# Where a shared affine step is applied: on the rows before they are scattered, or on the token tiles of each expert

## Chip, cores and metric

One Trainium2 chip, one of its cores. The metric is the time of one execution in device microseconds; the median of three runs stands for the kernel.

## What is computed

A two-layer diffusion backbone over 512 latent tokens of width 1024, with 256 context tokens; all in fp32. What matters here is the last sub-layer, a mixture of eight SwiGLU experts of which each token takes two:

```python
sh1, sc1, g1, sh2, sc2, g2 = jnp.split((silu_c @ w_mod[i] + b_mod[i])[:, None, :], 6, axis=-1)
...
x = layer_norm(DEEPNORM_ALPHA * x + g1 * mix, ln_g[i, 0], ln_b[i, 0])
h = x * (1 + sc2) + sh2
...
y_all = moe_swiglu(tokens, moe_router[fi], moe_w1[fi], moe_w3[fi], moe_w2[fi])   # top 2 of 8 experts
...
x = layer_norm(DEEPNORM_ALPHA * x + g2 * ff, ln_g[i, 1], ln_b[i, 1])
```

With n the plain normalised row (mean 0, variance 1), the experts' input is h = n * a + b and the residual is ALPHA * x = n * c + d, where a, b, c, d are vectors over the 1024 features. They lie in COEF[:, 3, 0..3, :], feature by partition, as columns of eight blocks of 128.

## The kernel before

Every matmul of weights is done as three matmuls of halves (`three`, L1998 to L2000): high weight by high activation, low weight by high, high weight by low. ACT makes the high part of each weight unit (`high`, L1030), VectorE (DVE) the low part (`low_part`, L1533), which also frees the raw buffer, and the sync engine (SP) then loads the next unit into it (L756). Each engine has its own program, and its order is written by hand; semaphores connect them.

After the last unit of the short convolution (`co`) the normalised rows are turned from feature-major (XZ) to token-major. TensorE's `rows(i)` transposes 128 tokens into two PSUM banks, ACT scales them by RSTD and SHIFTS into XR (L1145); XR holds n. TensorE's `spread` (L2330) broadcasts a coefficient vector over 128 partitions in PSUM, and DVE's `affine_tile` forms HT = XR * a + b (L1738, L1739, L1748, L1769). GpSimd (POOL) scatters HT by an indirect DMA, twice per 128 tokens, into `dispatched_x` in memory (L855), waits for all eight scatters, and loads the 256 rows of expert 0 into XG (L874). Meanwhile DVE works out the routing numbers, and then, with two more spreads, turns XR in place into the residual n * c + d (`xr_ready`). A fifth spread and ACT copy (L1230) put the gate row g2 into memory for the last stage (`row_d`).

HT lies in the same memory as the low parts of units 2 and 3 (LOB), so DVE splits those two only after the scatter.

Then the experts run, one after another, in seven groups each. A group has six weight units: 0 and 1 for the first half of up (`up_first`), 2 and 3 for the second (`up_second`), 4 and 5 for down. An expert with up to 128 tokens works on one tile of rows; one with few more adds a "piece" of 32 or 64 rows, multiplied straight from the raw weights in RAW (L2379, L2455), and raw buffers are then reloaded only after the piece has read them; one with more works on two tiles. In this run expert 0, 3, 4, 5 and 7 have one tile, 1 and 6 a tile and a piece, 2 two tiles.

Before an expert, its rows in XG are turned to feature-major by `token_tiles(i)`, four tiles of two feature blocks: TensorE transposes into a PSUM bank (L2369), ACT copies to XTH, the high part (L1167), and a narrow part to XTF for the piece (L1168), and DVE subtracts for XTL, the low part (L1832). `up_first` takes the tiles in that order and waits for each XTL in its first pass over the features. For expert 0 TensorE waits ahead of them for the load, XR's residual form and the gate row. For the others the tiles sit in the last group of the expert before: on ACT and DVE three of them behind the second `hidden` (the turned hidden tile), then unit 3's high part on ACT (unit 2's low part on DVE), the fourth tile, the result's copy out of PSUM (`result`, to YS), and only then ACT's high part of unit 4 and DVE's low part of unit 3. POOL loads the next expert's rows into XG as soon as the transposes are done, then stores the result.

Of the kernel before, what the change touches and what calls it, by code (L numbers as in the profile page):

```python
# [25 lines left out]
P = 128  # L26
# [110 lines left out]
NO_KIND = 4  # L137


def program(nc, small, xT_in, ctxT_in, rope, maskin, rconst, lnrow, w_mod, w_pre, w_moe, out):  # L140
    with ExitStack() as ctx:
# [7 lines left out]
        def put(name, shape, dt, at=None):  # L149
# [83 lines left out]
        HT = put("ht", [P, 4, D], F32, o_al)  # L233
# [76 lines left out]
        ROW = put("g2_row", [1, D], F32, r2 + 68608)  # L310
# [4 lines left out]
        row_d = nc.dram_tensor("g2_row_kept", [1, D], F32).ap()  # L315
# [32 lines left out]
        wra_ready, wsum_ready, spread_full, ht_ready = map(sem, (  # L348
            "router_scaled", "router_sums", "affine_rows_full", "ht_ready"))
# [10 lines left out]
        row_ready, row_out, xr_ready, g2_in = map(sem, ("g2_row_ready", "g2_row_out", "residual_rows", "g2_in"))  # L360
# [60 lines left out]
        XT_ORDER = (0, 1, 3, 2)  # L421

# [12 lines left out]
        def arrived_rows(i, over):  # L435

            return (YS[:, 0, :], YS[:, 1, :]) if i == over == 0 else (YG[i][0][:], YG[i][1][:])

# [265 lines left out]
        def _(sp):  # L704
# [73 lines left out]
            def last_rows(n):  # L778
                sp.dma_start(G2R[:], row_d[0:1, :].partition_broadcast(P)).then_inc(g2_in, 16)
# [3 lines left out]
            sp.wait_ge(row_out, 16)  # L783
            sp.wait_ge(xt_full, 4 * NE)
# [22 lines left out]
        def _(pool):  # L807
# [72 lines left out]
            with pool.Fori(0, NE - 1) as e:  # L880
                pool.wait_ge(xt_full, e * 4 + 4)
# [31 lines left out]
        def _(act):  # L913
# [229 lines left out]
            for i in range(4):  # L1143
                act.wait_ge(tr_full, i + 1)
                act.activation(XR[:, i, :].rearrange("p (b n) -> p b n", b=2), PS[:, 2 + 2 * (i % 2):4 + 2 * (i % 2), :],  # L1145
                               ACT.Identity, bias=SHIFTS[:, i:i + 1], scale=RSTD[:, i:i + 1]).then_inc(tr_free, 1)
            act.wait_ge(gate_in, 1)
# [15 lines left out]
            def token_tiles(i):  # L1163
# [62 lines left out]
            turn_e["xt"] = 4  # L1226
            for j in (2, 3, 4):
                high(j)
            act.wait_ge(spread_full, 5)
            act.activation(ROW[:].rearrange("p (b n) -> p b n", b=2), PS[0:1, 2:4, :], ACT.Copy).then_inc(row_ready, 1)  # L1230
            act.wait_ge(row_ready, 1)
            act.dma_start(row_d, ROW[:]).then_inc(row_out, 16)
# [3 lines left out]
            act.wait_ge(row_out, 16)  # L1236
# [38 lines left out]
        def _(dve):  # L1275
# [458 lines left out]
            def affine_tile(dst, i, first, second):  # L1734

                src = XR[:, i, :].rearrange("p (b n) -> p b n", b=2)
                d = dst[:, i, :].rearrange("p (b n) -> p b n", b=2)
                step(dve.tensor_tensor(d, src, PS[:, first:first + 2, :], ALU.mult))  # L1738
                return dve.tensor_tensor(d, d, PS[:, second:second + 2, :], ALU.add)  # L1739

            def row_tile(i):
                dve.wait_ge(tr_free, i + 1)
                affine_tile(HT, i, 0, 6).then_inc(ht_ready, 1)

            first_row = HT[:, 0, :].rearrange("p (b n) -> p b n", b=2)
            dve.wait_ge(tr_free, 1)
            dve.wait_ge(spread_full, 1)
            dve.tensor_tensor(first_row, XR[:, 0, :].rearrange("p (b n) -> p b n", b=2), PS[:, 0:2, :], ALU.mult)  # L1748
# [19 lines left out]
            dve.wait_ge(spread_full, 2)  # L1768
            dve.tensor_tensor(first_row, first_row, PS[:, 6:8, :], ALU.add).then_inc(ht_ready, 1)  # L1769
            for i in range(1, 4):  # L1770
                row_tile(i)
# [56 lines left out]
            def token_tiles(i):  # L1828
# [3 lines left out]
                dve.tensor_tensor(XTL[:, 2 * q:2 * q + 2, :].rearrange("p k n -> p (k n)"), PS[:, q, :],  # L1832
                                  XTH[:, 2 * q:2 * q + 2, :].rearrange("p k n -> p (k n)").bitcast(F32),
# [91 lines left out]
            with t.loop(dve, NE - 1, turn_e) as e:  # L1925
# [9 lines left out]
            with dve.If(n_over > 0):  # L1935
# [4 lines left out]
                step(dve.tensor_scalar(DF[:], DF[:], float(N_ROWS - 1), None, ALU.subtract))  # L1940
                step(dve.tensor_tensor(DF[:], DF[:], over, ALU.mult))
                step(dve.tensor_scalar(DF[:], DF[:], float(N_ROWS - 1), None, ALU.add))
# [50 lines left out]
        def _(pe):  # L1993
# [321 lines left out]
            def rows(i):  # L2315
                if i < 2:
# [366 lines left out]
```

## Time and profile before

| | us |
|---|---|
| median of 3 runs | 2208.92 (2208.74 to 2209.15) |
| the profiled execution | 2208.28 |
| its span, first to last instruction | 2206.7 |
| TensorE matmul busy | 2129.4 (96%) |
| VectorE busy | 1529.2 (69%) |
| ScalarE busy | 1138.8 (52%) |
| mean granted TensorE clock | 0.985 |

Times in the rows are microseconds from the start of the span. Busy shares are means over stages with different limits, and matmuls are pipelined, so their ends overlap the next start; the start of a row is the surer number. PE is TensorE, ACT ScalarE, POOL GpSimd.

### The profile page before, as it was taken

What the parts mean: (1) busy time and instruction counts of PE and PEld (TensorE: products, weight loads), DVE (VectorE), ACT (ScalarE), POOL (GpSimd) and SP (SyncE); (2) the same over time, 40 slices, a digit from 0 to 9 for tenths busy, and PEclk for the clock granted to TensorE, in tenths of its full rate; (3) what the DMA queues carried; (4) which work ended last, traced back from release to release, by engine and by line L of the source; (5) the groups of instructions that cost most, each with busy time, mean ns of one, the idle gap of its engine ahead of it and who ended that gap; (6) DMA issues with size and microseconds to landing.
All of it is one profiled execution on the core that took longest, in us unless ns stands there. A gap on an engine that the chain in (4) does not pass through costs nothing.

```text
span 2206.7 us, 33590 instructions
## 1 busy us (share of the span) xinstructions
PE 2129.4 (96%) x12100; PEld 1701.9 (77%) x12101; DVE 1529.2 (69%) x1415; ACT 1138.8 (52%) x1290; POOL 375.4 (17%) x249
## 2 busy tenths in 40 slices
PE   6999999999999999789999999999999999999997
PEld 4866688888887988678777788888888887666785
DVE  3467766666577544689766644459999997555898
ACT  4136635222223522367655534348788876544685
POOL 0030005999991000100000000000000000000101
PEclk8999999999999999899999999999999999999998
DMA  8573023555443222499676755549999997555994
GB/s 325 205 282 129 1 99 115 191 186 199 162 177 133 77 94 77 154 356 371 264 277 267 301 196 189 197 174 401 372 382 371 381 380 291 233 215 207 378 378 170
DMA packets 78020, 516.40 MB, mean 234 GB/s; under 512 B 8961, under 2 KB 9089, under 8 KB 20866
## 3 DMA queue, kind: packets, MB, share of 16 engines
q1 hardware_dynamic: 61488, 442.98, 52.2%
q0 software_dynamic: 16464, 72.50, 8.8%
q8 instruction: 46, 0.75, 0.1%
q14 instruction: 20, 0.16, 0.0%
q10 hardware_dynamic: 2, 0.00, 0.0%
HBM read 482.94 MB, written 32.51 MB: 234 GB/s over the span
## 4 chain that ended last, share of the span: by engine, by line
PE 89%; DVE 6%; ACT 2%; issue 2%; DMA 1%; SPq 0%; DVEq 0%; ACTq 0%
PE ps L1998 26%; PE ps L2000 25%; PE ps L1999 25%; PE ps L2379 3%; PE ps L2455 2%; PE ps L2445 1%; PE ps L614 1%; PE ps L647 1%; PE ps L658 1%; DVE lo L1285 1%; PE ps L2057 1%; DVE fl L1589 1%; PE ps L2176 1%; DMA raw_pair<-w_mod 1%; DVE nrm L578 0%
## 5 line engine op out<-in xcount | busy, mean ns | idle before, releaser
L1998 PE MATMUL ps<-ah,hi 128*128 128x512 f32 (+1 forms) x768 | 285.6, 372 | 5.7 <-DVE al L1450 2.4
L1999 PE MATMUL ps<-al,hi 128*128 128x512 f32 (+1 forms) x768 | 283.8, 370 | 0.0
L2000 PE MATMUL ps<-ah,lo 128*128 128x512 f32 (+1 forms) x768 | 283.7, 369 | 0.0
L1533 DVE TENSOR_TENSOR lo<-raw,hi 128x2048 fp32r<-128x2048 f32 x112 | 255.8, 2284 | 0.0
L1533 DVE TENSOR_TENSOR lob<-raw_pair,hib 128x2048 fp32r<-128x2048 f32 x112 | 251.7, 2283 | 0.4 <-ACT hib L1030 0.4
L1533 DVE TENSOR_TENSOR loa<-raw_pair,hia 128x2048 fp32r<-128x2048 f32 x112 | 251.1, 2283 | 1.1 <-ACT hia L1030 1.1
L1285 DVE TENSOR_TENSOR lo<-raw_pair,hi 128x2048 fp32r<-128x2048 f32 x59 | 193.2, 3278 | 78.5 <-ACT hi L919 76.2
L1030 ACT ACTIVATE hia<-raw_pair 128x2048 fp32r<-128x2048 f32 x112 | 214.3, 1914 | 51.2 <-DMA raw_pair<-w_moe 51.1
L1030 ACT ACTIVATE hi<-raw 128x2048 fp32r<-128x2048 f32 x112 | 214.7, 1917 | 10.7 <-DMA raw<-w_moe 10.7
L1030 ACT ACTIVATE hib<-raw_pair 128x2048 fp32r<-128x2048 f32 x112 | 214.8, 1919 | 3.4 <-DMA raw_pair<-w_moe 3.4
L1998 PE MATMUL ps<-hia,xth 128*128 128x512 f32 x504 | 203.6, 404 | 2.1 <-issue 2.1
L1998 PE MATMUL ps<-hib,xth 128*128 128x512 f32 x504 | 202.4, 402 | 2.2 <-issue 2.2
L1998 PE MATMUL ps<-hi,hh 128*128 128x512 f32 x504 | 201.4, 400 | 2.9 <-DVE hl L1825 2.9
L1155 ACT ACTIVATE se<-ps 128x512 f32<-128x512 f32 x112 | 66.9, 598 | 257.4 <-PE ps L2000 257.4
L1999 PE MATMUL ps<-lob,xth 128*128 128x512 f32 x504 | 196.6, 390 | 1.0 <-issue 1.0
L1999 PE MATMUL ps<-lo,hh 128*128 128x512 f32 x504 | 197.4, 392 | 0.0
L2000 PE MATMUL ps<-hi,hl 128*128 128x512 f32 x504 | 197.2, 391 | 0.0
L2000 PE MATMUL ps<-hia,xtl 128*128 128x512 f32 x504 | 197.1, 391 | 0.0
L2000 PE MATMUL ps<-hib,xtl 128*128 128x512 f32 x504 | 196.9, 391 | 0.0
L1999 PE MATMUL ps<-loa,xth 128*128 128x512 f32 x504 | 196.8, 390 | 0.0
L1821 DVE TENSOR_TENSOR he<-se,ps 128x512 f32<-128x512 f32 x112 | 77.0, 687 | 170.1 <-ACT se L1155 170.0
L867 POOL DMA_DIRECT2D expert_y<-ys x7 | 5.1, 722 | 1042.6 <-DVE ys L1839 1042.6
(336 smaller groups left out, 4062.4 us busy)
## 6 DMA issues: line engine op xcount, KB each, us to landing
raw_pair<-w_moe SPq DMA_DIRECT2D x224, 1024.0 KB, 6.6
raw<-w_moe SPq DMA_DIRECT2D x112, 1024.0 KB, 6.6
raw_pair<-w_pre SPq DMA_DIRECT2D x59, 1024.0 KB, 4.8
raw_pair<-w_mod SPq DMA_DIRECT2D x20, 1024.0 KB, 7.1
raw_pair<-w_mod POOLq DMA_DIRECT2D x14, 1024.0 KB, 5.1
rawm<-w_mod POOLq DMA_DIRECT2D x14, 1024.0 KB, 5.1
dispatched_x<-zt POOLq DMA_DIRECT2D x22, 512.0 KB, 10.8
xg<-dispatched_x POOLq DMA_DIRECT2D x8, 1024.0 KB, 11.4
```

Of the source, the lines that this page charges most:

```text
L614: return pe.matmul(PSF[:, at:at + BLK * n], Q[rows_, j, b * BLK:(b + 1) * BLK], keys[rows_], start=True, stop=True, skip_group_check=True)
L647: ins = pe.transpose(PSF[:, 3072 + (i - a) * BLK:3072 + (i - a + 1) * BLK], PR[2 * (p % 2) + f][:, c * BLK:(c + 1) * BLK], ident)
L1030: act.activation(HI_OF[j], raw8(r), ACT.Copy).then_inc(hi_ready[h], 1)
L1155: act.activation(SE[:], up_view(q, 0), ACT.Silu).then_inc(se_ready, 1)
L1285: dve.tensor_tensor(LO[h][:], RAW[r][:], HI[h][:].bitcast(F32), ALU.subtract).then_inc(raw_used[r], 1)
L1533: dve.tensor_tensor(LO_OF[j], raw8(r), HI_OF[j].bitcast(F32), ALU.subtract).then_inc(raw_used[r], 1)
L1821: dve.tensor_tensor(HE[:], SE[:], up_view(q, 1), ALU.mult).then_inc(he_ready, 1)
L1998: pe.matmul(outp, wh, ah, start=first, stop=False, skip_group_check=True)
L1999: pe.matmul(outp, wh, al, start=False, stop=False, skip_group_check=True)
L2000: return pe.matmul(outp, wl, ah, start=False, stop=last, skip_group_check=True)
L2379: ins = pe.matmul(outs[m * j:m * (j + 1), :, 0:wide], XTF[:, k, 0:m], RAWU[q][:, :, k, wide * j:wide * (j + 1)], start=(k == 0), stop=(k = ...
L2455: ins = pe.matmul(PS[m * c:m * (c + 1), 6, 0:wide], HF[:, k, 0:m], w[:, k, wide * c:wide * (c + 1)], start=False, stop=True, skip_group_ch ...
```

## The change

What is scattered is the plain row n, straight from XR; HT and DVE's two passes for it go. The affine n * a + b is applied later, per expert: in feature-major form a and b are one number per partition, so ACT's `token_tiles` applies them while it takes the turned tile out of PSUM, in two passes per tile (one per feature block), and writes the result over the part of XG that was turned. XTH, XTF and XTL are then made from that copy. The residual n * c + d is no longer formed before the experts: c, d and the gate row are turned to rows by two small transposes and stored to memory; in expert 2 (`SCALED_AT`) POOL loads c and d, spread over the partitions, into XG's place (NEWC), and DVE scales one XR tile behind each of four groups. XG is reloaded only after XTL is made, and in expert 2 after XR is scaled. DVE splits units 2 and 3 before the token tiles. TensorE's `rows` take four different bank pairs. Expert 0's rows still go through memory.

```diff
-            for i in range(4):
-                pool.wait_ge(ht_ready, i + 1)
+                pool.wait_ge(tr_free, i + 1)
...
-                                            HT[:, i, :], None).then_inc(scattered, 16)
+                                            XR[:, i, :], None).then_inc(scattered, 16)
...
-            with pool.Fori(0, NE - 1) as e:
-                pool.wait_ge(xt_full, e * 4 + 4)
+            with pool.Fori(0, SCALED_AT) as e:
+                pool.wait_ge(xtl_ready, e * 4 + 4)
                 next_rows(e)
                 store(e, e + 1, True)
+            pool.wait_ge(row_out, 32)
+            pool.wait_ge(xtl_ready, SCALED_AT * 4 + 4)
+            pool.dma_start(NEWC[:], kept(0, 2).rearrange("p o (a n) -> p (o a) n", a=2)).then_inc(coef_in, 16)
+            pool.wait_ge(xr_ready, 4)
+            next_rows(SCALED_AT)
+            store(SCALED_AT, SCALED_AT + 1, True)
+            with pool.Fori(SCALED_AT + 1, NE - 1) as e:
+                pool.wait_ge(xtl_ready, e * 4 + 4)
...
+            act.wait_ge(rows_turned, 1)
+            act.activation(COEF_ROWS[:], PS[0:2 * KD, 4, 0:P], ACT.Copy)
+            act.activation(G2_ROWS[:], PS[0:KD, 4, P:2 * P], ACT.Copy).then_inc(row_ready, 1)
+            act.wait_ge(row_ready, 1)
+            act.dma_start(row_d[0:2 * KD, :], COEF_ROWS[:]).then_inc(row_out, 16)
+            act.dma_start(row_d[2 * KD:3 * KD, :], G2_ROWS[:]).then_inc(row_out, 16)
...
                 act.wait_ge(xt_full, t.n("xt"))
-                act.activation(XTH[:, 2 * q:2 * q + 2, :].rearrange("p k n -> p (k n)"), PS[:, q, :], ACT.Copy)
-                act.activation(XTF[:, 2 * q:2 * q + 2, :],
-                               PS[:, q, :].rearrange("p (k n) -> p k n", k=2)[:, :, P:P + PIECE_MAX],
+                for k in (2 * q, 2 * q + 1):
+                    ins = act.activation(scaled_tile(q)[:, k % 2, :], PS[:, q, (k % 2) * CAP:(k % 2 + 1) * CAP],
+                                         ACT.Identity, bias=COEF[:, 3, 1, k:k + 1], scale=COEF[:, 3, 0, k:k + 1])
+                ins.then_inc(xtm_ready, 1)
+                act.wait_ge(xtm_ready, t.n("xtm"))
+                act.activation(XTH[:, 2 * q:2 * q + 2, :], scaled_tile(q), ACT.Copy)
+                act.activation(XTF[:, 2 * q:2 * q + 2, :], scaled_tile(q)[:, :, P:P + PIECE_MAX],
                                ACT.Copy).then_inc(xth_ready, 1)
...
-            dve.wait_ge(spread_full, 4)
-            for i in range(4):
-                ins = affine_tile(XR, i, 0, 6)
-            ins.then_inc(xr_ready, 1)
...
+            low_part(2)
+            low_part(3)
             for i in range(4):
                 token_tiles(i)
+
+            def residual_rows(i):
+                step(dve.tensor_tensor(XR[:, i, :], XR[:, i, :], NEWC[:, 0, :], ALU.mult))
+                dve.tensor_tensor(XR[:, i, :], XR[:, i, :], NEWC[:, 1, :], ALU.add).then_inc(xr_ready, 1)
+
+            with t.loop(dve, SCALED_AT, turn_e) as e:
+                with t.loop(dve, GROUPS - 1, turn):
+                    group()
+                group(e + 1)
+            group()
             dve.wait_ge(scattered, 16 * 8)
-            low_part(2)
-            low_part(3)
+            dve.wait_ge(coef_in, 16)
+            for i in range(4):
+                residual_rows(i)
+                group()
...
+            pair(1)
             rows(0)
-            pair(0)
-            spread(0, COEF[:, 3, 0, :])
+            pair(2)
+            rows(1)
+            pe.wait_ge(shift_ready, 5)
+            rows(2)
             pe.wait_ge(tr_free, 1)
             pe.wait_ge(mask_ready, 1)
...
-            pe.wait_ge(ht_ready, 4)
-            spread(0, COEF[:, 3, 2, :])
-            spread(6, COEF[:, 3, 3, :])
-            pe.wait_ge(tr_free, 4)
-            spread(2, MOD[:, 0, 88:96])
+            pair(0)
+            rows(3)
+            pe.wait_ge(tr_free, 2)
+            pe.transpose(PS[0:2 * KD, 4, 0:P], COEF[:, 3, 2:4, :].rearrange("p a k -> p (a k)"), ident)
+            pe.transpose(PS[0:KD, 4, P:2 * P], MOD[:, 0, 88:96], ident).then_inc(rows_turned, 1)
...
                     pe.wait_ge(xg_in, 16)
-                    pe.wait_ge(xr_ready, 1)
-                    pe.wait_ge(row_ready, 1)
```

## Rows read from the trace of the kernel before

**Rows 1.** Page, chain that ended last: share of the span by engine

```profile
PE 89%; DVE 6%; ACT 2%; issue 2%; DMA 1%; SPq 0%; DVEq 0%; ACTq 0%
```

**Rows 2.** Timeline before expert 0: start, duration, instruction, count, idle before and releaser

```profile
915.36 1.21 DVE L1769 TENSOR_TENSOR ht<-ht,ps 128x1024 f32<-128x1024 f32 x1
...
939.18 1.22 DVE L1739 TENSOR_TENSOR xr<-xr,ps 128x1024 f32<-128x1024 f32 x1
...
917.47 1.07 POOL L855 DMA_INDIRECT dispatched_x<-ht,di  x1 [246.25 <-DVE ht L1769]
...
931.51 0.77 POOL L874 DMA_DIRECT2D xg<-dispatched_x  x1 [4.10 <-DMA dispatched_x<-ht,di]
...
940.68 3.65 PE L2369 MATMUL ps<-small,xg 128*128 128x128 f32 x16 [8.92 <-DVE xr L1739]
...
952.51 0.50 PE L1998 MATMUL ps<-hib,xth 128*128 128x512 f32 x1 [2.17 <-issue]
```

**Rows 3.** One line's instructions: L874, the load of expert 0's rows

```profile
DMA to landing us min/median/max: 5.7/5.7/5.7
```

**Rows 4.** Timeline at the change from expert 3 to 4, three engines

```profile
1601.44 0.60 ACT L1167 ACTIVATE xth<-ps 128x512 fp32r<-128x512 f32 x1
...
1603.35 1.99 ACT L1030 ACTIVATE hib<-raw_pair 128x2048 fp32r<-128x2048 f32 x1
...
1606.89 0.69 DVE L1832 TENSOR_TENSOR xtl<-ps,xth 128x512 fp32r<-128x512 f32 x1 [0.44 <-ACT xtf L1168]
...
1608.63 2.28 DVE L1533 TENSOR_TENSOR lob<-raw_pair,hib 128x2048 fp32r<-128x2048 f32 x1
...
1610.03 0.39 PE L1998 MATMUL ps<-hia,xth 128*128 128x512 f32 x1
...
1611.40 0.40 PE L1998 MATMUL ps<-hib,xth 128*128 128x512 f32 x1
```

**Rows 5.** ACT timeline of earlier stages, and its groups by form (last line)

```profile
326.66 0.60 ACT L997 ACTIVATE tmp<-xz,coef 128x256 f32<-128x256 f32 x1 [1.28 <-DVE xz L1432]
327.30 0.42 ACT L1000 ACTIVATE ah<-tmp 128x256 fp32r<-128x256 f32 x1
...
369.15 4.03 ACT L959 ACTIVATE xz<-xz,coef 128x256 f32<-128x256 f32 x8
...
L1036 ACT ACTIVATE fh<-tmp 128x512 f32 x18 | 11.4, 632 | 15.5 <-DVE tmp L1585 15.5
```

**Rows 6.** Busy per stretch: PE, PEld, DVE, ACT, POOL, PEclk, DMA share, GB/s

```profile
941.00:946.00 5.00, 5.00 (x22) 4.63 (x21) 2.92 (x5) 3.06 (x8) 0.73 (x1) 0.56 0.99 411
...
951.00:956.00 5.00, 3.49 (x16) 2.88 (x17) 2.98 (x3) 2.67 (x4) 0.00 (x0) 1.00 1.00 407
```

**Rows 7.** Timeline at four other changes: ACT's first tile, TensorE's critical matmul

```profile
1065.50 0.60 ACT L1167 ACTIVATE xth<-ps 128x512 fp32r<-128x512 f32 x1
...
1074.16 0.39 PE L1998 MATMUL ps<-hia,xth 128*128 128x512 f32 x1
...
1239.51 0.60 ACT L1167 ACTIVATE xth<-ps 128x512 fp32r<-128x512 f32 x1
...
1249.06 0.39 PE L1998 MATMUL ps<-hia,xth 128*128 128x512 f32 x1
...
1476.44 0.60 ACT L1167 ACTIVATE xth<-ps 128x512 fp32r<-128x512 f32 x1
...
1488.83 0.40 PE L1998 MATMUL ps<-hib,xth 128*128 128x512 f32 x1
...
2050.36 0.60 ACT L1167 ACTIVATE xth<-ps 128x512 fp32r<-128x512 f32 x1
...
2062.42 0.39 PE L1998 MATMUL ps<-hib,xth 128*128 128x512 f32 x1
```

**Rows 8.** Timeline of expert 2: DVE's wait in a group, and POOL after the store

```profile
1285.73 0.69 DVE L1821 TENSOR_TENSOR he<-se,ps 128x512 f32<-128x512 f32 x1 [5.66 <-ACT se L1155]
...
1260.79 0.73 POOL L878 DMA_DIRECT2D xg<-dispatched_x  x1 [8.13 <-issue]
```

More of the change, by code:

```diff
@@ L1225, in _ @@
             turn_e = times(turn, GROUPS)
[L1226 removed]
+            turn_e.update({"xt": 4, "xtm": 4})
             for j in (2, 3, 4):
                 high(j)
[L1229 to L1232, printed above, removed]
             act.wait_ge(back_ready, 1)
@@ L1831, in token_tiles @@
                 dve.wait_ge(xth_ready, t.n("xth"))
-                dve.tensor_tensor(XTL[:, 2 * q:2 * q + 2, :].rearrange("p k n -> p (k n)"), PS[:, q, :],
-                                  XTH[:, 2 * q:2 * q + 2, :].rearrange("p k n -> p (k n)").bitcast(F32),
+                dve.tensor_tensor(XTL[:, 2 * q:2 * q + 2, :], scaled_tile(q), XTH[:, 2 * q:2 * q + 2, :].bitcast(F32),
                                   ALU.subtract).then_inc(xtl_ready, 1)
@@ L1919, in _ @@
             dve.sem_inc(ys_b, 1)
+            low_part(2)
+            low_part(3)
             for i in range(4):
                 token_tiles(i)
-            dve.wait_ge(scattered, 16 * 8)
-            low_part(2)
-            low_part(3)
-            with t.loop(dve, NE - 1, turn_e) as e:
+            def residual_rows(i):
[6 more added lines that the diff above has]
+            group()
+            dve.wait_ge(scattered, 16 * 8)
+            dve.wait_ge(coef_in, 16)
+            for i in range(4):
+                residual_rows(i)
+                group()
+            with t.loop(dve, GROUPS - 6, turn):
+                group()
+            group(SCALED_AT + 1)
+            with t.loop(dve, NE - 2 - SCALED_AT, turn_e, SCALED_AT + 1) as e:
                 with t.loop(dve, GROUPS - 1, turn):
@@ L2315, in rows @@
             def rows(i):
-                if i < 2:
-                    pair(1 + i)
-                else:
-                    pe.wait_ge(tr_free, i - 1)
-                if i == 2:
-                    pe.wait_ge(dest_ready, 1)
                 for k in range(KD):
-                    ins = pe.transpose(PS[:, 2 + 2 * (i % 2) + k // 4, (k % 4) * P:(k % 4 + 1) * P],
+                    ins = pe.transpose(PS[:, ROW_BANKS[i] + k // 4, (k % 4) * P:(k % 4 + 1) * P],
                                        XZ[:, k, i * P:(i + 1) * P], ident)
                 ins.then_inc(tr_full, 1)
-            def spread(bank, col):
-                for k in range(KD):
-                    ins = pe.matmul(PS[:, bank + k // 4, (k % 4) * P:(k % 4 + 1) * P],
-                                    col[:, k:k + 1].to_broadcast([P, P]), ident, start=True, stop=True,
-                                    skip_group_check=True)
-                ins.then_inc(spread_full, 1)
+            pair(1)
             rows(0)
-            pair(0)
-            spread(0, COEF[:, 3, 0, :])
+            pair(2)
+            rows(1)
+            pe.wait_ge(shift_ready, 5)
+            rows(2)
             pe.wait_ge(tr_free, 1)
@@ L2347, in _ @@
             ins.then_inc(pos_full, 1)
-            pe.wait_ge(shift_ready, 5)
-            spread(6, COEF[:, 3, 1, :])
-            for i in range(1, 4):
-                rows(i)
-            pe.wait_ge(ht_ready, 4)
-            spread(0, COEF[:, 3, 2, :])
-            spread(6, COEF[:, 3, 3, :])
-            pe.wait_ge(tr_free, 4)
-            spread(2, MOD[:, 0, 88:96])
+            pair(0)
[3 more added lines that the diff above has]
+            pe.transpose(PS[0:KD, 4, P:2 * P], MOD[:, 0, 88:96], ident).then_inc(rows_turned, 1)
             def arrived(j):
```

52 lines of the change are left out of this document (23 added, 29 removed).

## Prediction

> **What bounds the kernel now.** I read the chain of waits first, by engine: nine tenths of the path that sets the end is TensorE [rows 1]. So the question for any edit is not how busy ScalarE (ACT) or VectorE (DVE) is, but at which places TensorE stands and who lets it go. Then I went through the timeline around the two places that the change touches.
>
> The first place is the start of expert 0. TensorE's rows of the token transposes (L2369) begin at 940.68 after 8.92 us of idle time that DVE's last affine row ended [rows 2]: DVE's eight passes over XR, 1.22 us for the last one shown. The rows of the expert, which the transposes read, had landed before that: their load was issued at 931.51 [rows 2] and took 5.7 us [rows 3], so they were there at 937.2. The load itself waited for the scatter, the scatter for the first HT row: DVE's add began at 915.36, right behind the copy of the destinations, ended at 916.57, and GpSimd (POOL) began 0.90 us later, at 917.47 [rows 2].
>
> The second place is each of the seven changes of expert, where the token tiles of the next expert are turned, copied and split in the last group of the old one. There the reader should see how little room there is [rows 4]: ACT takes the three first tiles from 1601.44 to 1603.35, 0.64 us each, then the high part of unit 3, then the fourth tile; DVE takes the low part of that tile at 1606.89 and the low part of unit 3 at 1608.63, which ends at 1610.91; TensorE needs the fourth tile at 1610.03 and unit 3's low part at 1611.40, and does not idle. Half a microsecond is the whole slack at the second of these.
>
> **The change part by part: the start.** The two HT passes before the first scatter go: the scatter can start when the destinations are there, about 915.4 + 0.9 = 916.3, 1.15 us earlier. Its eight issues and their transfers stay, so the load of expert 0's rows is issued at 930.36 and lands at 936.06. TensorE no longer waits for XR or the gate row, so this landing is what ends last; with 0.28 us from DVE's end (940.40) to TensorE's start, as before, the transposes begin at 936.34, 4.34 us earlier. The rest of what goes (spreads of coefficients on TensorE, DVE's HT and XR passes, 16 in all) ran in the shade of the scatter or is contained in that wait. What comes in their place, two small turns on TensorE, two copies and two small stores on ACT's queue, has from about 915 to 936 to finish; the low parts of units 2 and 3, now ahead of the tiles on DVE, lie in that stretch too.
>
> From there ACT sets the pace. **One tile on ACT** becomes two Identity passes with scale and bias (128x256), a wait of ACT on itself, the XTH copy, now from SBUF, and the XTF copy. The eight Identities of L959 take 4.03 us together, 0.49 apart; Identity followed by a waiting copy of its result is 0.64 from start to start (326.66 to 327.30); a 512-wide copy from SBUF takes 0.63, less 0.09 of overlap [rows 5]; XTF with the turn to the next tile I estimate at 0.16, the part of today's 0.64 that the wide copy leaves. Sum: 0.49 + 0.64 + 0.54 + 0.16 = 1.83. These Identities read SBUF and the new ones PSUM, where the plain copies are slightly shorter: I take 1.80, with 1.70 and 1.90 as ends.
>
> At the start: transposes 936.34, first tile turned and seen by ACT 1.2 later (a quarter of 3.65 and 0.28), ACT 1.93 to its XTF's end, DVE 0.04 + 0.69, 0.28 to TensorE: 940.5; then one tile per 1.80, the fourth at 945.9, and its six matmuls of 0.23 us (1610.03 to 1611.40 [rows 4]): up_first ends at 947.2. Before, it ended at 952.51 - 2.17 = 950.34 [rows 2]. **Gain 3.1 us**, less than the 4.34 because ACT now paces what the transposes paced. TensorE starts cold either way: 0.56 of the clock is granted from 941 to 946, nearly all of it at 1.2 GHz, and 1.00 from 951 [rows 6]. Were it to stay at 1.2 GHz through the four tiles, each would take 2.7 us in place of the 1.80, and the gain would be lost (-0.5). The 2.17 us gap that follows goes to "issue"; I leave it. If it was in truth the wait for unit 3's low part (which the old order had behind the tiles) it goes too, and the gain is 5.3. The Trainium skill ("Advanced Engine Details and Errata", ISA Cache) says that TensorE's code comes in blocks of 256 instructions of which only a few are held; by that rule a first pass through an expert's code pays for its loading, the gap stays, and the sum is the one with 3.1. The row's label speaks for that and does not settle it.
>
> **The change of expert.** Let T be ACT's first tile start. With 1.80 per tile, the high part of unit 3 starts at T + 5.4, the fourth tile 1.85 later, its XTF ends 1.93 after that, and DVE begins the low part of the tile 0.04 later: T + 9.2. It ends 0.69 later, and with 0.28 TensorE can use the tile at **T + 10.2**. Behind it on DVE's queue stand the YS copy and the low part of unit 3, which starts 1.74 later (1608.63 against 1606.89) and takes 2.28: TensorE can use unit 3 at **T + 13.5**. Nobody hides this: TensorE is full there [rows 4]. Against the moments at which TensorE now comes to them:
> - expert 3 to 4: T = 1601.44, unit 3 at 1614.9 against 1611.40: 3.5 us late [rows 4]; 4 to 5 is the same pattern: 3.5
> - 0 to 1: the next expert has a piece, whose load of unit 0 hangs on the end of up_first; fourth tile at 1075.7 against 1074.16: 1.6 [rows 7]; 5 to 6 the same pattern: 1.6
> - 1 to 2: the next expert has two tiles of rows, so unit 3 is not pressing; fourth tile at 1249.7 against 1249.06: 0.6 [rows 7]
> - 2 to 3: unit 3 at 1489.9 against 1488.83: 1.1 [rows 7]
> - 6 to 7: unit 3 at 2063.9 against 2062.42: 1.4 [rows 7]
>
> Sum **13.3 us**. The four tiles enter each place once, so 0.1 us per tile moves the sum by 7 x 0.4 = 2.8: 10.5 at 1.70, 16.1 at 1.90. It is not given back inside the expert, as TensorE has no other idle time there.
>
> **Expert 2.** Eight DVE passes of 1.2 us, two in each of four groups, come ahead of a gated product that DVE waits 5.66 us for [rows 8]: nothing, at most 5 us once if the coefficients landed late. Their load comes behind the store that ends at 1260.8 [rows 8] and is needed when that wait begins, at 1280.1. The next expert's rows then load some five groups later and are wanted at the expert's end. XG's reload now waits for the low parts in place of the transposes: nothing, it has a whole expert's time.
>
> **Sum.** The profiled run took 2208.28 us (span 2206.7), 0.64 under the median of the three runs. 13.3 - 3.1 = +10.2: 2218.5 against it, **2219** against the median. With both ends of the tile and of the start: +5.2 to +16.6, so 2214 to 2225.5.
>
> **Rivals.**
> - The start gains nothing: the rows land no earlier, or TensorE stays at 1.2 GHz through ACT's pace. For it: idle time before the tiles grows. Against: the landing at 937.2 is plain. 13.3 and 0.64: 2222.
> - The tile costs ACT much less, so that the changes of expert have room and the start wins: faster than before. The place is the 3 to 4 and 4 to 5 change; it decides at 1.45 us per tile, where the seven places cost 4.6 in all (2.1 twice, 0.2 twice, the rest none) and the start, paced faster by 4 x 0.35, gains 4.5. At 1.15 the places cost 1.8 and the start gains 5.7: 2205, and 2203 without the issue gap. Against it: 0.64 for Identity and waiting copy is what L997 and L1000 show in a pair [rows 5] that stands 32 times in the trace.
> - In between, 1.45 to 1.6 per tile, or the issue gap gone and TensorE finding some slack: 2206 to 2213, no measurable change.
> - TensorE's clock falls in the new waits. At 3 to 4 it would wait 1.6 us for the tile, work 1.4, wait 1.9 for unit 3. Half clock for a stretch like that at the start (0.56 from 941 to 946) costs some 2.5 us: 5 us at two places, 2224; at all six that wait by over a microsecond, 2234. Against: behind the gap of 2.17 us the stretch 951 to 956 has 1.00 [rows 6]. The rule that stands for it is in the Trainium skill, "TensorE: Matmul & The Clock Gate", HAM oscillation: a matmul loop that waits for its data each turn can start cold each turn.
>
> **How the numbers follow.** Forecast as summed 0.57; start gains nothing 0.13; in between 0.12; clock falls 0.08; faster 0.07; coefficients late in expert 2 (2224) 0.03. A measurement here tells 0.2%, 4.4 us, from no change: faster 0.07, same 0.12, slower 0.81. The range takes the ends of the sum and half of the in-between case below, and the mild form of the clock case above: 2211 to 2226.
>
> **What would show it.** Right: the token transposes at 936 to 937, waiting for the load; tiles on ACT 1.7 to 1.9 us apart; at 3 to 4 TensorE idle for about 3.5 us in two pieces, waiting for XTL and for unit 3's low part, and about half that at 0 to 1; expert 2's DVE with no new wait of TensorE. Wrong: tiles under 1.45 apart, a start that stays near 940, granted clock below 1.00 behind the changes of expert, or waits of TensorE in expert 2.

## The result, and the profile after

The changed kernel took 2229.28 us (median of four runs, 2227.31 to 2231.46) against 2209.03 for the kernel before on the same chip: ratio 1.009, 95% interval 1.0073 to 1.0108. Slower, as forecast, but by 20.2 us where 10.2 were forecast, and outside the range of 2211 to 2226. The profiled run took 2227.31 us, span 2225.6, so 18.9 us more span than before.

The page of the changed kernel, the span and the chain that ended last by engine (compare [rows 1]):

```profile
span 2225.6 us, 33405 instructions
...
PE 85%; DVE 5%; ACT 4%; issue 3%; DMA 2%; POOL 0%; SPq 0%; DVEq 0%; ACTq 0%; POOLq 0%
```

TensorE (PE) gave up four points of the chain: ACT took two of them, "issue" and DMA one each. Where that stands, the timeline tells. I cut it at two landmarks per expert, the first transpose of its token tiles and the four one-column matmuls ahead of its first down step (L2522 here). "Start" is from the first to the second landmark of expert 0, "a to b" the same at a change of expert, "inside" from there to the next expert's transposes. In us:

| stretch | before | after | forecast, difference | measured, difference |
|---|---|---|---|---|
| first transpose of expert 0 at | 940.68 | 938.37 | -4.3 | -2.3 |
| start | 18.98 | 23.02 | +1.2 | +4.0 |
| 0 to 1 | 21.20 | 22.48 | +1.6 | +1.3 |
| inside expert 1 | 152.80 | 156.05 | 0 | +3.3 |
| 1 to 2 | 28.55 | 28.94 | +0.6 | +0.4 |
| inside expert 2 | 208.39 | 208.38 | 0 | 0.0 |
| 2 to 3 | 18.97 | 22.12 | +1.1 | +3.2 |
| 3 to 4 | 16.55 | 20.05 | +3.5 | +3.5 |
| 4 to 5 | 16.57 | 20.06 | +3.5 | +3.5 |
| 5 to 6 | 24.31 | 25.58 | +1.6 | +1.3 |
| 6 to 7 | 18.65 | 20.06 | +1.4 | +1.4 |

The other insides and the end differ by -0.6 together. So four places carry the error: the first transposes, which came forward by 2.3 us instead of 4.3, the start, expert 1, and the change 2 to 3.

Timeline of the changed kernel before and in the start, on POOL, PE and DVE (start, duration, instruction, count, idle before and releaser; compare [rows 2]), and below it the stretches that answer to [rows 6]:

```profile
917.70 1.07 POOL L867 DMA_INDIRECT dispatched_x<-xr,di  x1 [242.87 <-DVE di L1780]
...
932.96 0.77 POOL L886 DMA_DIRECT2D xg<-dispatched_x  x1 [3.44 <-DMA dispatched_x<-xr,di]
...
938.37 3.65 PE L2375 MATMUL ps<-small,xg 128*128 128x128 f32 x16 [22.44 <-DMA xg<-dispatched_x]
...
948.79 0.40 PE L2021 MATMUL ps<-hia,xtl 128*128 128x512 f32 x1
953.48 0.80 PE L2019 MATMUL ps<-hib,xth 128*128 128x512 f32 x1 [4.29 <-issue]
...
946.78 0.69 DVE L1837 TENSOR_TENSOR xtl<-xg,xth 128x512 fp32r<-128x512 f32 x1 [1.08 <-ACT xtf L1201]
```

```profile
951.00:956.00 5.00, 2.52 (x6) 2.06 (x7) 1.75 (x1) 0.62 (x1) 0.00 (x0) 0.52 0.99 410
956.00:961.00 5.00, 5.00 (x20) 4.00 (x20) 2.05 (x2) 2.85 (x4) 0.00 (x0) 0.80 0.72 293
```

As forecast, the transposes now wait for the rows' load (the releaser is DMA), and up_first ends at 949.19, 1.15 earlier than before. Then all of it is lost: the gap put down to "issue" is 4.29 us instead of 2.17, and behind it the granted clock is 0.52 and 0.80, so the first matmuls of up_second run near the 1.2 GHz level.

Timeline of the changed kernel: on ACT one tile at the change 0 to 1, then PE's two waits at the change 3 to 4, where before it had neither [rows 4], and the gap at 2 to 3:

```profile
1067.86 1.03 ACT L1196 ACTIVATE xg<-ps,coef 128x256 f32<-128x256 f32 x2
1068.91 0.63 ACT L1200 ACTIVATE xth<-xg 128x512 fp32r<-128x512 f32 x1
1069.45 0.29 ACT L1201 ACTIVATE xtf<-xg 128x128 f32<-128x128 f32 x1
1069.65 1.00 ACT L1196 ACTIVATE xg<-ps,coef 128x256 f32<-128x256 f32 x2
...
1621.23 0.50 PE L2019 MATMUL ps<-hia,xth 128*128 128x512 f32 x1 [1.05 <-DVE xtl L1837]
...
1624.80 0.50 PE L2019 MATMUL ps<-hib,xth 128*128 128x512 f32 x1 [1.93 <-DVE lob L1561]
...
1499.14 0.50 PE L2019 MATMUL ps<-hib,xth 128*128 128x512 f32 x1 [2.86 <-issue]
```

A tile takes ACT 1.77 to 1.79 us (1067.86 to 1069.65): the forecast 1.80. The wait of 2.86 us at 2 to 3 is "issue" again; nothing of the kind stood there before.

Expert 1, first group: the result store on POOL, the weight loads on SP's queue, and ACT's first high part, which waits for unit 0:

```profile
1079.53 0.71 POOL L879 DMA_DIRECT2D expert_y<-ys  x1 [130.53 <-DVE ys L1843]
...
1080.78 1.67 SPq L768 DMA_DIRECT2D raw_pair<-w_moe  x2
...
1087.85 1.92 ACT L1052 ACTIVATE hia<-raw_pair 128x2048 fp32r<-128x2048 f32 x1 [5.83 <-DMA raw_pair<-w_moe]
```

Before, the store was issued at 1073.57 and the loads at 1077.16, 3.6 us apart; now they are 1.25 us apart, and unit 0 is on ACT 7.07 us after the issue of its load (before: 1077.16 to 1082.96, 5.80). Later PE waits for what hangs on it (0.99 and 1.40 us). PE's waits of over 0.2 us in this expert sum to 2.83 us, 1.16 before; the rest of the 3.3 us is about what the clock behind them took (run 9).

### The profile page after: what moved, and what is told of

Read it like the earlier page. It is cut to its first block, busy times and chain, and to the rows that moved or that the text cites. A ratio compares the mean times of both kernels' runs of the same rounds, so it can differ in the third digit from the quotient of the medians.

```text
span 2225.6 us, 33405 instructions
## 1 busy us (share of the span) xinstructions
PE 2129.9 (96%) x12022; PEld 1696.3 (76%) x12023; DVE 1520.0 (68%) x1407; ACT 1171.6 (53%) x1355; POOL 377.3 (17%) x250
## 4 chain that ended last, share of the span: by engine, by line
PE 85%; DVE 5%; ACT 4%; issue 3%; DMA 2%; POOL 0%; SPq 0%; DVEq 0%; ACTq 0%; POOLq 0%
PE ps L2019 25%; PE ps L2021 24%; PE ps L2020 24%; PE ps L2385 3%; PE ps L2461 2%; PE ps L659 1%; PE ps L626 1%; PE ps L670 1%; PE ps L2451 1%; ACT xg L1196 1%; DVE lo L1313 1%; ACT hib L1052 1%; DVE fl L1617 1%; DMA raw_pair<-w_mod 1%; PE ps L2078 1%
## 5 line engine op out<-in xcount | busy, mean ns | idle before, releaser
L1052 ACT ACTIVATE hi<-raw 128x2048 fp32r<-128x2048 f32 x112 | 214.5, 1915 | 10.7 <-DMA raw<-w_moe 10.7
L1830 DVE TENSOR_TENSOR hl<-ps,hh 128x512 fp32r<-128x512 f32 x112 | 77.4, 691 | 143.4 <-ACT hf L1188 143.4
```

The lines of the kernel that those rows point to most:

```text
L1052: act.activation(HI_OF[j], raw8(r), ACT.Copy).then_inc(hi_ready[h], 1)
L1830: dve.tensor_tensor(HL[:].rearrange("p a n -> p (a n)"), PS[:, 2 * q, :], HH[:].rearrange("p a n -> p (a n)").bitcast(F32), ALU.subtract). ...
```

## The experiments

Ten runs. The theories: **the tile** (ACT's 0.9 us more per tile is the cause of everything behind the start), **load pressure** and **code placement** for the "issue" gaps, **store against loads** for expert 1. Times are medians, ratios are to the kernel before on the same chip.

**1. The old tiles.** The changed kernel with ACT's direct copies and DVE's subtraction from PSUM:

```diff
-                for k in (2 * q, 2 * q + 1):
-                    ins = act.activation(scaled_tile(q)[:, k % 2, :], ...)
-                ins.then_inc(xtm_ready, 1)
-                act.wait_ge(xtm_ready, t.n("xtm"))
-                act.activation(XTH[...], scaled_tile(q), ACT.Copy)
+                act.activation(XTH[...], PS[:, q, :], ACT.Copy)
...
```

> The changed kernel (2229.3 us) with the token tiles of the kernel before: ScalarE copies PSUM straight into XTH and XTF and VectorE subtracts from PSUM; the two Identity instructions and the wait on xtm_ready are gone. Left out of the computation: scale and bias of the token tiles, so the experts see plain normalised rows. Theory A (the longer tile on ScalarE is the cause of all that is lost behind the start: 14.5 us at the seven changes of expert and 3.25 us inside expert 1): both go, 2229.3 - 17.8 = 2211.5, with PE reaching expert 0 still about 1.7 us later than before. Rival B (the 3.25 us inside expert 1 and the extra 2 us at the change 2 to 3 come from somewhere else, such as the code of the loops having moved): only the 13.3 us forecast go, about 2216.

Measured 2202.47 us, ratio 0.9968 (0.9956 to 0.9981): 6 us faster than before. All changes of expert are back (21.12, 28.59, 19.14, 16.54, 16.54, 24.31, 18.59), expert 1 takes 152.85, and the start, which this expectation left as it was, is 17.31. PE and DVE at the start:

```profile
937.22 3.65 PE L2372 MATMUL ps<-small,xg 128*128 128x128 f32 x16 [22.73 <-DMA xg<-dispatched_x]
...
948.65 0.50 PE L2016 MATMUL ps<-hib,xth 128*128 128x512 f32 x1 [2.23 <-issue]
...
941.70 0.69 DVE L1833 TENSOR_TENSOR xtl<-ps,xth 128x512 fp32r<-128x512 f32 x1 [0.16 <-ACT xtf L1196]
```

PE's program is the same as in the changed kernel, yet the gap is 2.23 again. The run is 9 us below the 2211.5 of theory A, mostly because the start became 5.7 us shorter too. So without the longer tile none of the loss is there, at the start neither, and rival B, by which part of it stays, falls.

**2. The low parts late.** DVE's `low_part(2)` and `low_part(3)` go back behind the token tiles of expert 0.

```diff
-            low_part(2)
-            low_part(3)
             for i in range(4):
                 token_tiles(i)
+            low_part(2)
+            low_part(3)
```

> The changed kernel with VectorE's low parts 2 and 3 put back behind the token tiles of expert 0, so that the loads of units 2 and 3 are issued after the first piece rather than with units 0 and 1 at 940 to 943 us. Theory A (PE's gap of 4.29 us ahead of up_second's first matmul, 2.17 before, is long because five weight loads are in flight at once): the gap falls back to about 2.2 us and the run to about 2227. Rival B (the gap has to do with where the instructions stand in PE's program, not with the loads): the gap stays at about 4.3 us, the run at 2229 or up to 2 us above, as the two low parts of 1.9 us each now end later.

Measured 2221.72 us (2220.36 to 2228.09, the profiled one being the highest), ratio 1.0058 (1.0041 to 1.0074). The start took 22.42. The gap became a wait for DVE:

```profile
952.62 0.79 PE L2019 MATMUL ps<-hib,xth 128*128 128x512 f32 x1 [3.20 <-DVE lob L1561]
```

Neither expectation fits: the gap is neither 2.2 nor 4.3, since the low parts themselves end last now (952.1). Load pressure is neither shown nor excluded by this run; run 1 speaks against it, since there the low parts lie where the change put them and the gap is short.

**3. Code placement.** Five spreads (40 multiplications by the identity, 80 matmul records) into idle banks, in PE's idle time before expert 0.

```diff
+            pe.wait_ge(tr_free, 4)
+            for col in (COEF[:, 3, 0, :], ..., MOD[:, 0, 88:96]):
+                for k in range(KD):
+                    pe.matmul(PS[:, 6 + k // 4, ...], col[:, k:k + 1].to_broadcast([P, P]), ident, ...)
```

> The changed kernel with 40 matmuls (128x128) added on PE into two idle PSUM banks ahead of the token tiles of expert 0, where PE has over 20 us of idle time, about as many instructions as the kernel before had there for the spread of the coefficients. Theory A (PE's instructions have moved in its program, which makes the gap ahead of up_second 4.29 instead of 2.17 us and gives the new gap of 2.86 us at the change 2 to 3): both gaps go back and the run falls by 3.5 to 4 us, to about 2225.5. Rival B (placement has nothing to do with it): 2229. Rival C (only the granted clock profits, as PE is busy shortly before up_first): up_first is shorter by up to 1 us, 2228.

Measured 2223.56 us, ratio 1.0071 (1.0054 to 1.0088). At the start the gap is longer, at 2 to 3 it is gone, and a wait for DVE of the forecast kind stands in its place:

```profile
953.48 0.80 PE L2019 MATMUL ps<-hib,xth 128*128 128x512 f32 x1 [5.15 <-issue]
...
1495.77 0.50 PE L2019 MATMUL ps<-hib,xth 128*128 128x512 f32 x1 [0.80 <-DVE lob L1561]
```

2 to 3 took 20.05 us, 1.1 over before: the forecast to a tenth. So where the code stands decides whether there is a gap at 2 to 3, but not how long the one at the start is: theory A holds at one of two places. Run 1 has the changed kernel's PE code and no gap at 2 to 3 either: there it takes both, the moved code and the longer tile.

**4. The residual alone.** The kernel before, with nothing but the residual's move into expert 2 (its rows of coefficients through memory, NEWC, four scaled tiles behind groups). Scatter of scaled HT rows and token tiles are those of before.

```diff
-            dve.wait_ge(spread_full, 4)
-            for i in range(4):
-                ins = affine_tile(XR, i, 0, 6)
...
+            dve.wait_ge(coef_in, 16)
+            for i in range(4):
+                residual_rows(i)
+                group()
```

> The kernel before (2208.9 us) with one part of the change alone: the four residual row tiles are no longer scaled before expert 0 but inside expert 2, from coefficient rows that go through memory; the scattered rows are still scaled ahead of the scatter, and the token tiles are those of before. Theory A (VectorE's affine work on the residual rows and its spread on PE stand on the way into expert 0, and the residual is free in expert 2): up to 3 us less, 2206 to 2207. Rival B (the way into expert 0 is set by the scatter and the load of the rows, both unchanged here): 2209. Rival C (the stall at the change 2 to 3 or a longer start gap comes with the code that was inserted, whatever the tiles do): 2211 to 2213.

Measured 2204.71 us (ten runs), ratio 0.9984 (0.9974 to 0.9993): theory A. The start takes 17.32 us, expert 2 208.38, 2 to 3 19.00. Of the kernels here that leave nothing out this is the fastest, faster than both. Run 1 is 2.2 us below it, with intervals that overlap; as an estimate from these two, that is about all that scattering plain rows can bring beyond the residual's move, were its affine part free.

**5. All tiles first.** One wait more on PE before expert 0.

```diff
                     for i in range(4):
                         token_tiles(i)
+                    pe.wait_ge(xtl_ready, 4)
```

> The changed kernel with one wait more: before expert 0, PE waits for all four token tiles (xtl_ready at 4) instead of taking them tile by tile inside up_first. In all six traces so far the first matmul of up_second starts 4.9 to 6.9 us after the end of the last XTL of expert 0, however early up_first was done. Theory A (PE's gap there is counted from the release of PE's last wait on a tile, not from the end of up_first): up_second starts 5 to 7 us after the last XTL as before, at about 953.5 us of the span if up_first is through by then, and the gap shrinks from 4.29 us to under 1 us; the run loses at most the time by which the later up_first overruns, 0 to 3 us: 2229 to 2232. Rival B (the gap is a price of its own behind up_first): the gap stays at 4 us or more behind an up_first that ends 6 to 8 us after the last XTL, and up_second starts at 958 or later: 2233 or more.

Measured 2227.81 us, ratio 1.0085 (1.0069 to 1.0102). DVE's last tile, the first matmul of up_first, and the passage to up_second:

```profile
945.94 0.69 DVE L1837 TENSOR_TENSOR xtl<-xg,xth 128x512 fp32r<-128x512 f32 x1 [1.07 <-ACT xtf L1201]
...
949.27 0.79 PE L2019 MATMUL ps<-hia,xth 128*128 128x512 f32 x1 [8.09 <-issue]
...
956.67 0.39 PE L2021 MATMUL ps<-hia,xtl 128*128 128x512 f32 x1
957.04 0.50 PE L2019 MATMUL ps<-hib,xth 128*128 128x512 f32 x1
```

Between up_first and up_second there is no gap any more, so it was no price behind up_first. But 2.64 us of "issue" now stand between the end of the last tile (946.63) and the first matmul, and up_second starts at 957.04, 10.4 us behind the last tile and later than the expected 953.5: up_first began late and ran its first matmuls at 0.63 us. So a long up_first behind the last wait hides whatever makes the gap. What the 2.64 us are is not shown: no packet of the "instruction" queue (see below) begins in them, and the code that enters the expert, a number read into a register and branches, now stands between the wait and the first matmul.

**6. The store late.** POOL holds the stores of experts 0 and 1 until the next expert is in its first group.

```diff
                 next_rows(e)
+                pool.wait_ge(hh_ready, e * (2 * GROUPS) + (2 * GROUPS + 2))
                 store(e, e + 1, True)
```

> The changed kernel with GpSimd's stores of the results of experts 0 and 1 held back until the second hidden tile of the next expert's first group, some 18 us later. Theory A (expert 1 loses 3.25 us inside its first group because the store, which the longer tiles have pushed from 1073.6 to 1079.5 us, now shares the DMA engines with the loads of units 0 and 1 issued at 1080.8): the first unit lands in about 5.8 us instead of 7.1, expert 1 takes 153 us again instead of 156.05, the run falls to about 2226. Rival B (the loads themselves start later because ScalarE frees the slots later, and the store does nothing): expert 1 still takes 155 to 156 us, the run stays at 2229.

Measured 2227.53 us, ratio 1.0081 (1.0062 to 1.01). Expert 1 took 151.83 instead of 156.05; unit 0 was on ACT 4.8 us after its load's issue. But expert 2 took 214.39 instead of 208.38. SP's queue, ACT and DVE:

```profile
1078.40 0.99 SPq L768 DMA_DIRECT2D raw_pair<-w_moe  x2
...
1083.23 1.92 ACT L1053 ACTIVATE hia<-raw_pair 128x2048 fp32r<-128x2048 f32 x1 [3.59 <-DMA raw_pair<-w_moe]
...
1292.26 1.23 DVE L1931 TENSOR_TENSOR xr<-xr,residual_coef 128x1024 f32<-128x1024 f32 x1 [11.53 <-DMA residual_coef<-rows_kept]
```

Theory A is right for expert 1, and the whole run shows nothing of it: behind the late store of expert 1 on POOL's queue stands the load of the residual's coefficients, and DVE waited 11.53 us for them. That is the prediction's rival "coefficients late", made by hand; it cost 6.0 us, where the prediction had at most 5.

**7. Low part before the result.** On DVE:

```diff
                     token_tiles(3)
-                    result(upto)
-                low_part(3)
+                low_part(3)
+                if upto is not None:
+                    result(upto)
```

> The changed kernel with two steps of VectorE exchanged at each change of expert: low part 3 now comes ahead of the copy of the result to YS (1.22 us). Theory A (at the changes 3 to 4 and 4 to 5 the second of PE's two waits, 1.93 us on lob, is VectorE's queue: XTL of the last tile, result copy, then the low part): that wait shrinks to about 0.8 us, each of the two changes loses 2.4 us instead of 3.5, the others gain less, and the run falls by 2 to 4 us, to 2225 to 2227. Rival B (the low part is late because ScalarE's high part is): no change at 2229. Rival C (the store of the result, now some 2 us later, meets more of the loads): 2230 to 2232.

Measured 2221.76 us (2220.07 to 2222.46), ratio 1.0058 (1.0041 to 1.0074). PE at the change 3 to 4:

```profile
1618.70 0.50 PE L2020 MATMUL ps<-hia,xth 128*128 128x512 f32 x1 [1.04 <-DVE xtl L1837]
...
1621.15 0.50 PE L2020 MATMUL ps<-hib,xth 128*128 128x512 f32 x1 [0.77 <-DVE lob L1561]
```

The first wait stands, the second went from 1.93 to 0.77; 3 to 4, 4 to 5 and 6 to 7 take 18.92, 18.91 and 18.88, each 1.1 to 1.2 less. Theory A, by the waits; the whole run is 3 us below its 2225 to 2227, and its transposes began at 935.78, 2.6 us earlier than in the first profile, in a stretch that this edit does not touch. Expert 1 still took 155.94. Inside expert 6 1.5 us were lost again (181.34 against 179.88), whose cause was not followed.

**8. Half the passes.** One Identity of 128x512 per tile in place of two of 128x256.

```diff
-                for k in (2 * q, 2 * q + 1):
-                    ins = act.activation(scaled_tile(q)[:, k % 2, :], ...)
-                ins.then_inc(xtm_ready, 1)
+                k = 2 * q
+                act.activation(scaled_tile(q), PS[:, q, :]..., ACT.Identity, bias=COEF[:, 3, 1, k:k + 1], ...).then_inc(xtm_ready, 1)
```

> The changed kernel with one Identity of 128x512 per token tile on ScalarE instead of two of 128x256, so the tile should take about 1.3 us of ScalarE instead of 1.77 (0.87 before), with every wait and handshake kept. Left out of the computation: each odd block of 128 features gets the scale and bias of the even block beside it. Theory A (what is lost is proportional to the length of the four tiles): about half of the loss against the tiles of before goes, which is half of 2229 - 2202.5, so 2214 to 2218, with 3 to 4 losing about 1.8 us instead of 3.5. Rival B (the handshake between the Identity and the copies, or the tile being read from SBUF, is what costs): 2225 or more.

Measured 2220.76 us, ratio 1.0054 (1.0037 to 1.0071): between the two expectations. ACT's tile takes 1.54 us, not 1.3. 0 to 1 takes 21.51 (0.3 over before), 1 to 2 28.55 (nothing), but 3 to 4 20.68, longer than with the longer tile. PE there, and its clock in the stretch (columns as in [rows 6]):

```profile
1618.67 0.50 PE L2018 MATMUL ps<-hib,xth 128*128 128x512 f32 x1 [1.91 <-DVE lob L1560]
```

```profile
1618.00:1622.00 4.00, 3.33 (x9) 2.62 (x10) 3.17 (x3) 1.31 (x1) 2.78 (x6) 0.66 0.93 317
```

The wait for the tile is gone. The wait for unit 3's low part has not shrunk, as PE comes to it earlier too, and behind it the granted clock fell to 0.66, which in run 9 costs 1.58 us at this place. So the loss is not proportional to the tile: there are separate steps, and the clock sits on top.

**9. The changed kernel again**, on the chip of run 10.

> The changed kernel itself once more, beside the next run on the same chip, as the base for differences of a few us: 2224 to 2231 us, with the same terms: about 23 us from the token tiles of expert 0 to the start of its down step (19 before), 156 us in expert 1 (152.8 before), 20 us at each of the changes 3 to 4 and 4 to 5 (16.6 before).

Measured 2225.36 us (2222.41 to 2229.98), ratio 1.0068 (1.0048 to 1.0088). Start 23.11, expert 1 154.75, but 2 to 3 24.75 and 3 to 4 21.63, where the first profile has 22.12 and 20.05. The waits are the same in both (1.91 and 1.93 us at 3 to 4); what differs is the clock after them. This run, then the first profile of the same kernel:

```profile
1626.00:1630.00 4.00, 4.00 (x13) 3.11 (x12) 1.96 (x2) 1.27 (x3) 1.25 (x3) 0.57 1.01 287
```

```profile
1626.00:1630.00 4.00, 4.00 (x21) 3.25 (x20) 3.07 (x3) 2.57 (x4) 1.07 (x2) 1.00 0.99 270
```

One and the same wait of 1.9 us is followed by 1.00 in one execution and by 0.57 in another, 1.58 us apart. Several such waits can make up part of the 7.6 us between executions of this kernel; no more than that is shown. In expert 1 it is the other way round. Here PE's waits of over 0.2 us sum to 3.05 us, in the first profile to 2.83, and yet it is this run that loses less (2.0 us against 3.3 over before). The first profile, then this run:

```profile
1094.00:1099.00 5.00, 3.16 (x15) 2.10 (x14) 4.65 (x4) 4.42 (x5) 0.00 (x0) 0.90 0.99 418
1099.00:1104.00 5.00, 5.00 (x18) 4.00 (x17) 4.78 (x3) 2.60 (x2) 0.00 (x0) 0.76 0.76 315
```

```profile
1094.00:1099.00 5.00, 2.96 (x17) 1.91 (x16) 4.42 (x4) 4.13 (x5) 0.00 (x0) 1.00 1.00 419
1099.00:1104.00 5.00, 5.00 (x65) 4.10 (x67) 4.49 (x3) 2.90 (x2) 0.00 (x0) 1.00 0.65 267
```

**10. Two repairs.** Run 7's exchange, and the store held back for expert 0 alone.

```diff
-            with pool.Fori(0, SCALED_AT) as e:
+            pool.wait_ge(xtl_ready, 4)
+            next_rows(0)
+            pool.wait_ge(hh_ready, 2 * GROUPS + 2)
+            store(0, 1, True)
+            with pool.Fori(1, SCALED_AT) as e:
```

> The changed kernel with both repairs that worked alone: low part 3 ahead of the result copy on VectorE, and the store of expert 0 alone (no longer that of expert 1) held back to the second hidden tile of expert 1. Theory A (the two causes are separate and add up): expert 1 takes about 152 us (-4.2), the changes 3 to 4, 4 to 5 and 6 to 7 are 1.1 us shorter each (-3.3), expert 2 keeps its 208.4 us, so 7.5 us less than the changed kernel beside it, about 2219 to 2221. Rival B (the store held back costs again at the change 1 to 2 or in expert 2 what it saved in expert 1, as in the run with both stores held, where expert 2 took 214.4): 3 to 4 us less only. Either way the kernel before, at 2208.5, is not reached, as the tiles' 1.77 us stay at the start and at the changes.

Measured 2220.45 us (2219.86 to 2222.47), ratio 1.0053 (1.0036 to 1.007): in the range of theory A, but only 4.9 us less than run 9 beside it, where A has 7.5. By the profile both causes act and add: expert 1 151.82, 3 to 4 18.93, 6 to 7 18.90, expert 2 208.39; inside expert 6 again 1.4 us are lost. And the run settles the gap at 2 to 3. DVE there, and PE:

```profile
1487.38 0.69 DVE L1841 TENSOR_TENSOR xtl<-xg,xth 128x512 fp32r<-128x512 f32 x1 [0.68 <-ACT xtf L1205]
1487.98 2.28 DVE L1565 TENSOR_TENSOR lob<-raw_pair,hib 128x2048 fp32r<-128x2048 f32 x1
...
1493.64 0.50 PE L2024 MATMUL ps<-hib,xth 128*128 128x512 f32 x1 [2.76 <-issue]
```

Unit 3's low part is done at 1490.26, 3.4 us before PE goes on: DVE is not what it waits for.

## Why the prediction missed

**Right by its own working.** The tile (1.77 for 1.80), and with it six of the seven changes of expert to 0.3 us: 3 to 4 and 4 to 5 at 3.5, in two waits of the forecast kind, 6 to 7 at 1.4. That 3 to 4 and 4 to 5 show just 3.5 is in part luck of the profiled execution: in run 9 the same waits, with the clock behind them, cost 5.1 at each. Expert 2 absorbed the residual to 0.01 us. The transposes wait for the load of the rows.

**The step that failed: "The 2.17 us gap that follows goes to 'issue'; I leave it".** The gap is not a constant behind up_first. From the end of DVE's last tile (XTL) to the first matmul of up_second:

| kernel | last XTL ends | up_second starts | between | gap |
|---|---|---|---|---|
| before | 945.85 | 952.51 | 6.66 | 2.17 |
| after | 947.47 | 953.48 | 6.01 | 4.29 |
| run 1, old tiles | 942.39 | 948.65 | 6.26 | 2.23 |
| run 3, placement | 946.61 | 953.48 | 6.87 | 5.15 |
| run 9, after again | 946.83 | 953.45 | 6.62 | 4.89 |

The distance to the last tile is 6.0 to 6.9 us, in runs 4, 6, 7, 8 and 10 too (4.9 in run 2, where DVE is named as the releaser); the gap is what up_first leaves of it. With the short tile up_first has most of its matmuls still ahead when the last tile is there (4.0 us of work in run 1); with the long one PE follows ACT tile by tile and has 1.7 us left. So a later last tile passes through in full, and the sum may not credit the earlier end of up_first. The distance holds where only the six matmuls of one tile stand behind the last wait; in run 5 all 24 of up_first do, it is 10.4 us, and there is no gap. At 2 to 3, the last tile ends 1.1 us later after its first transpose than in run 1 (10.6 against 9.5 us) and there the 2.86 us appear.

What the end of the gap follows is a packet of the DMA queue named "instruction", 16 KB in about 1 us; by that name, code is being loaded. At the start it begins at 951.01 in the changed kernel and at 946.28 in run 1, and up_second starts 1.4 us behind its end in the changed kernel and in runs 1 and 5 to 10, 2.05 us behind it in the kernel before and in run 3 (1.6 in run 4, 1.8 in run 2). At 2 to 3 of the changed kernel a packet begins 13.9 us after the first transpose, and PE goes on 1.45 to 1.47 us behind its end in all eight traces that have a gap there; in run 1 it begins at 10.7 us, and PE has no gap; in the kernel before and in runs 3 and 4 there is none in that stretch, and no gap. The queue's line of the changed kernel for the stretch 949 to 953, then for 1494 to 1500 (packets, MB, share of 16 engines):

```profile
q8 instruction: 1, 0.02, 1.6%
```

```profile
q8 instruction: 1, 0.02, 1.0%
```

The Trainium skill ("Advanced Engine Details and Errata", ISA Cache) gives blocks of 256 instructions of which few are held; the trace agrees in that a block of 16 KB moves there. What the prediction drew from it, that the gap "stays", was wrong: it stays only while the wait ahead of it comes no later. That the load starts only once PE's sequencer is past that wait is read from the times, not shown: at the start the packet begins 3.5 to 4.2 us behind the last tile, but 2.1 us in run 2 and 8.0 in run 5, and at 2 to 3 it came 3.2 us later than in run 1, the tile only 1.1. What exactly starts it stays open.

**The price of that step.** Measured over forecast, the start has 2.8 us more: 2.1 of gap, and 0.8 in up_second, where the clock took more than the smaller gap inside it gave back (7.91 us, 7.15 before with a gap of 1.03 in it, 5.88 in run 1 at full clock). 2 to 3 has 2.0 more, where PE waits for a load of code too. The rival "TensorE's clock falls in the new waits" was thus no rival but a part of the outcome: after the 4.29 us gap and inside expert 1 in the profile, and after 1.9 us waits in some executions.

**The start, before the tiles.** The transposes came 2.0 us later than forecast: the scatter began at 917.70 for 916.3, as the counting on PE was later by 1.8 us (PE's row transposes already began 1.2 us later, behind unaltered code), and the load was issued 15.26 us after it for 14.04. Run 4, whose scatter is that of before, has 14.99 there, and began 2.6 us later: these are differences between executions of one stage, larger than the half microsecond to which the forecast was worked. In runs 5 to 10, whose code up to the transposes is that of the changed kernel, they began at 935.78 to 937.78; the forecast of 936.34 lies among them, and the first profile was a late one. The load, though, was issued 15.0 to 15.9 us after the scatter in every trace but that of the kernel before, and why that one had 14.04 is open.

**Expert 1: "It is not given back inside the expert", and a loss wasn't looked for.** The cause is a shift of two queues against each other. The store hangs on the last result copy, behind four long tiles; the loads hang on freed slots, which come sooner. Their distance shrank from 3.6 to 1.25 us, and 1 MB of store went between the loads: +3.3 us, which runs 6 and 10 remove. About half of it is waiting (1.7 us), the rest the clock that fell behind these waits; in run 9, where it did not fall, the loss is 2.0 us. The other insides show no such loss.

Sum over the forecast of 10.2: 2.0 (transposes) + 2.8 (start) + 2.0 (2 to 3) + 3.3 (expert 1) - 0.8 (the other changes) - 0.6 (the rest) = 8.7; measured 18.9.

## What to carry to other kernels

A gap labelled "issue" behind a long run of matmuls is not a fixed price: look for a packet of the "instruction" queue in it and for the last wait ahead of it, and if the gap's end keeps its distance to that wait in two kernels, count from the wait. When an engine's step before a DMA issue grows, check which other queue's loads it is moved against, not only who waits for its result. And split a change into its parts before judging it: of two moves in this one, the residual's gains 3.8 us alone, and the tile's costs more than that.

## What was not expected of the hardware

TensorE's granted clock after a wait is not a function of that wait's length: 1.9 us at the same place is followed by 1.00 or by 0.57 (run 9). Waits far below those of the start can thus cost 1.6 us more than themselves.

POOL's issue of an indirect DMA slowed down while DVE ran the two low parts (924.19 to 928.68 in the changed kernel). The seventh issue there, and in run 2, where DVE has nothing to do at that time:

```profile
925.41 1.92 POOL L867 DMA_INDIRECT dispatched_x<-xr,di  x1 [0.30 <-issue]
```

```profile
925.73 0.96 POOL L867 DMA_INDIRECT dispatched_x<-xr,di  x1 [0.30 <-issue]
```

The eighth shows the same (1.89 and 0.96); DVE's passes of the kernel before, which had one operand in PSUM, did not do it. The Trainium skill ("SBUF — State Buffer", SBUF: two separate sides) describes an SBUF port shared by the two engines that a VectorE instruction with two SBUF inputs can hold; the trace agrees. It cost nothing here: the load of the rows was issued 15.26 us after the first scatter in the one and 15.11 in the other.
